# The pass over the memory tokens as 68 units within the mixer's block, around the first tile's front; the sample's loads sent at once

**Trace summary.** One profiled execution on the slowest core, in us unless ns is written; L12 is line 12 of the kernel. 1 busy time (PEld: TensorE's weight loads), 2 busy tenths in 40 slices (PEclk: granted clock), 3 DMA queues, 4 the chain that ended last, 5 costly groups with the idle time before them and its releaser, 6 DMA issues. The chain is left out here.

```text
span 3276.8 us, 72012 instructions
## 1 busy us (share of the span) xinstructions
PE 3045.2 (93%) x31012; PEld 2669.1 (81%) x31012; DVE 1650.7 (50%) x2521; ACT 930.3 (28%) x1779; POOL 325.5 (10%) x332
## 2 busy tenths in 40 slices
PE   5999999999999999795898999999889999789998
PEld 4999999989999999554777888878777888578876
DVE  7576544566424444233666666666555322344443
ACT  3477533452212222001232323232223111211111
POOL 5000000000000000201232322323210000000000
PEclk9999999999999999897999999999999999899999
DMA  5011222331265222534233433342243433432221
GB/s 122 28 43 43 86 87 80 111 117 61 69 66 104 95 99 93 198 150 114 70 99 82 109 84 107 78 110 80 67 128 111 128 115 109 185 122 71 103 87 46
DMA packets 394545, 315.85 MB, mean 96 GB/s; under 512 B 88016, under 2 KB 362704, under 8 KB 393264
## 3 DMA queue, kind: packets, MB, share of 16 engines
q1 hardware_dynamic: 372000, 303.25, 31.6%
q0 software_dynamic: 2304, 8.39, 0.6%
q10 hardware_dynamic: 19984, 0.35, 0.4%
HBM read 191.78 MB, written 120.15 MB: 95 GB/s over the span
## 5 line engine op out<-in xcount | busy, mean ns | idle before, releaser
L1116 PE MATMUL in_ps<-in_hT_high,in_w_high 128*128 128x420 f32 x2080 | 752.6, 362 | 7.6 <-POOL in_hT_low L501 7.6
L1116 PE MATMUL in_ps<-in_hT_high,in_w_low 128*128 128x420 f32 x2080 | 736.2, 354 | 0.0
L1116 PE MATMUL in_ps<-in_hT_low,in_w_high 128*128 128x420 f32 x2080 | 736.0, 354 | 0.0
L1116 PEld LDWEIGHTS in_ps<-in_hT_high,in_w_high 128*128 128x128 f32 x2080 | 392.9, 189 | 33.2 <-issue 21.6
L1116 PEld LDWEIGHTS in_ps<-in_hT_low,in_w_high 128*128 128x128 f32 x2080 | 392.2, 189 | 13.0 <-issue 6.4
L1116 PEld LDWEIGHTS in_ps<-in_hT_high,in_w_low 128*128 128x128 f32 x2080 | 392.5, 189 | 7.3
L2879 PE MATMUL mixo_ps<-mixo_w_high,mixo_y_high 128*128 128x512 f32 x512 | 160.4, 395 | 2.3 <-DVE mixo_w_low L2848 2.3
L2879 PE MATMUL mixo_ps<-mixo_w_low,mixo_y_high 128*128 128x512 f32 x512 | 161.7, 396 | 0.0
L2879 PE MATMUL mixo_ps<-mixo_w_high,mixo_y_low 128*128 128x512 f32 x512 | 160.7, 395 | 0.0
L1765 ACT ACTIVATE mixp_tu_inv<-mixp_ps 128x512 f32<-128x512 f32 (+1 forms) x170 | 94.3, 555 | 203.8 <-PE mixp_ps L1867 202.6
L830 DVE SCALAR_TENSOR_TENSOR in_outs<-in_th,in_ps 128x416 f32<-128x416 f32 x100 | 58.2, 585 | 175.8 <-ACT in_th L557 175.8
(11 more groups left out here) (491 smaller groups left out, 5758.8 us busy)
## 6 DMA issues: line engine op xcount, KB each, us to landing
pc<-in_outs SPq DMA_DIRECT2D x270, 208.0 KB, 2.0
in_w_tile<-in_w_in_dram SPq DMA_DIRECT2D x52, 512.0 KB, 3.9
mixp_rw_in<-pc SPq DMA_DIRECT2D x16, 1024.0 KB, 5.9
mixo_y_in<-yt SPq DMA_DIRECT2D x16, 1024.0 KB, 6.2
mixp_hg_in<-pc SPq DMA_DIRECT2D x16, 768.0 KB, 4.6
pc<-in_full SPq DMA_DIRECT2D x8, 1040.0 KB, 6.2
in_x_in<-in_x_prompt_dram SPq DMA_DIRECT2D x16, 512.0 KB, 3.8
mixp_kr<-pc SPq DMA_DIRECT2D x32, 256.0 KB, 2.9
```

The costliest lines, as they stand in the source:

```text
L1116: last = pe.matmul(o, left(a, k), right(b, k), start=p is passes[0], stop=p is passes[-1])
```

**Timings so far.**

- median of 3 runs: 3278.24 us (3275.75 to 3278.87)
- profiled execution: its own time, its span: 3278.53 us, 3276.8 us
- mean granted TensorE clock: 0.977
- PE / PEld busy over the span: 93% / 81%
- DVE / ACT / POOL busy: 50% / 28% / 10%
- projection's last matmuls to memory pass's end, 1330 to 1479 us: PE busy 128.99 of 149.00 us, clock 0.93
- mixer's start and its front alone, 1479 to 1535 us: PE busy 22.78 of 56.00 us, clock 0.60
- prompt tiles, 1535 to 2350 us: PE busy 745.26 of 815.00 us, clock 0.99
- the sample's front, 2350 to 2382 us: PE busy 23.64 of 32.00 us, clock 0.84
- mixer's end, 2382 to 2456 us: PE busy 61.31 of 74.00 us, clock 0.97
- output pass's start, 2456 to 2493 us: PE busy 34.09 of 37.00 us, clock 0.87

**Task.**

```python
def mem_kv(mem, g, w_k, w_v):                      # mem (1, 256, 1024), weights 1024 x 1024
    m = rms_norm(mem, g)
    k = jnp.matmul(m, w_k).reshape(Bsz, MEM_LEN, MEM_HEADS, MEM_HEAD_DIM)
    v = jnp.matmul(m, w_v).reshape(Bsz, MEM_LEN, MEM_HEADS, MEM_HEAD_DIM)
    return k, v

def cross_attn(h, mk, mv, w_q, w_o):
    q = jnp.matmul(h, w_q).reshape(Bsz, T, MEM_HEADS, MEM_HEAD_DIM)
    s = jnp.einsum('bthd,bmhd->bhtm', q, mk).astype(jnp.float32) * (MEM_HEAD_DIM ** -0.5)
    p = jax.nn.softmax(s, axis=-1).astype(mv.dtype)
    o = jnp.einsum('bhtm,bmhd->bthd', p, mv).reshape(Bsz, T, D_MODEL)
    return jnp.matmul(o.astype(h.dtype), w_o)

# mixer and output projection, per layer
p = jnp.matmul(rms_norm(x, g_pre[l]), w_in[l])     # then RG-LRU, RWKV-7, SSD and HGRN2 on its columns
y = jnp.matmul(jnp.concatenate([ya, yb, yc, yd], axis=-1), w_out[l])
x = x + rms_norm(y, g_post[l])
mk, mv = mem_kv(mem_prompt, mem_g[l], mem_w_k[l], mem_w_v[l])   # returned too
```

**Change tried.**

`memory_pass` goes. Its work is cut into 68 units, each of one PSUM bank (of two, in turn) that PE fills and ScalarE empties; they run inside the mixer's block, around and between the steps of the front of tile 0: units 0 to 7 ahead of it, 8 to 19 between its steps, 20 to 67 behind it and ahead of the body of tile 0. The raw memory is turned, with its gain put on in the emptying; the root of the mean square is put on the rows of k and v instead, also in the emptying. One ring of eight slots takes w_k, w_v, w_q and w_o in turn, and k, v, qk and vo leave through two staging rows that ScalarE sends. Tile 0's first set of loads is sent at once and early, so are the sample's two sets. The output pass loads both tiles of y ahead of both of x, and VectorE splits the first y after a quarter of the weight's low parts.

```diff
@@ constants: identity made first, with a semaphore of its own
+        ident = self.masks["ident"]
...
+        pool.sem_inc(self.ident_made, 1)
...
@@ mixer_pass: buffers, the list of units
+        MT = MEM_LEN // P
+        memT = placed(nc, f"{tag}_memT", [P, KT, MEM_LEN], F32, top)
+        wqT = [placed(nc, f"{tag}_wqT{j}", [P, KT, P], F32, top + 4 * j * KT * P) for j in range(2)]
+        kvT = placed(nc, f"{tag}_kvT", [P, 2, KT, MEM_LEN], F32, top + 4 * KT * MEM_LEN)
+        ring = placed(nc, f"{tag}_ring", [P, KT, D_MODEL], F32, top + 12 * KT * MEM_LEN)
+        stage = placed(nc, f"{tag}_stage", [P, 2, D_MODEL], F32, top + 12 * KT * MEM_LEN + 4 * KT * D_MODEL)
+        mem_gain = [bv[:, 0, KT * k:KT * k + KT] for k in range(2)]
+        mem_rstd = bv[:, 1, 0:MT]
+        mem_in, mem_link, mem_scaled = sem("mem_in"), sem("mem_link"), sem("mem_scaled")
+        slot_in = [sem(f"slot_in{c}") for c in range(KT)]
+        slots_read, filled, emptied = sem("slots_read"), sem("filled"), sem("emptied")
+        staged_out = [sem(f"staged_out{j}") for j in range(2)]
+        pool_link = sem("pool_link")
+
+        units = [("memT", m, half) for m in range(MT) for half in range(2)]
+        units += [("kv", (0, m), half) for m in range(MT) for half in range(2)]
+        units += [("kvT", (0, 0), 0), ("kvT", (0, 0), 1), ("kv", (1, 0), 0), ("kvT", (0, 1), 0), ("kvT", (0, 1), 1),
+                  ("kv", (1, 0), 1), ("kv", (1, 1), 0), ("kvT", (1, 0), 0), ("kvT", (1, 0), 1), ("kv", (1, 1), 1),
+                  ("kvT", (1, 1), 0), ("kvT", (1, 1), 1), ("wqT", 0, 0), ("wqT", 0, 1)]
+        for t in range(1, KT):
+            units += [("wqT", t, 0), ("wqT", t, 1), ("qk", t - 1, 0), ("qk", t - 1, 1)]
+        units += [("qk", KT - 1, 0), ("qk", KT - 1, 1)]
+        units += [("vo", t, half) for t in range(KT) for half in range(2)]
+        unit_at = {u: n for n, u in enumerate(units)}
+        staged = [("kv", (a, m)) for a in range(2) for m in range(MT)] + [("qk", t) for t in range(KT)] + [("vo", t) for t in range(KT)]
+        UNIT_BANKS = (1, 2)
+        first_of = lambda kind, what: unit_at[kind, what, 0]
+
         in_loaded = [sem(f"in_loaded{j}") for j in range(NB)]
         loaded = [sem(f"loaded{j}") for j in range(NB)]
@@ mixer_pass, sync engine
+            def at_once(parts, arrived):
+
+                for dst, src in parts:
+                    sync.dma_start(dst, src).then_inc(arrived, 16)
+
...
             def sample_in():
...
-                one_by_one(parts, in_loaded[j], n * 16 * IN_LOADS)
+                at_once(parts, in_loaded[j])
...
             def sample_rest():
...
-                one_by_one(parts, loaded[j], n * 16 * LOADS)
+                at_once(parts, loaded[j])
...
-            load_in(0, 0, 0)
+            def load_slot(use, c):
+
+                if use == 3:
+                    sync.wait_ge(filled, unit_at["wqT", c, 1] + 1)
+                elif use and c == KT - 1:
+                    sync.wait_ge(filled, unit_at["kv", (use - 1, MT - 1), 1] + 1)
+                elif use:
+                    sync.wait_ge(slots_read, (KT - 1) * (use - 1) + c + 1)
+                sync.dma_start(ring[:, c, :], mem_weights[use][0, c * P:(c + 1) * P, :]).then_inc(slot_in[c], 16)
+
+            sync.sem_clear(range(over[0].num, over[-1].num + 1))
+            sync.dma_start(stage[:, :, :], mem_prompt[0, :, :].rearrange("(m p) d -> p m d", p=P)).then_inc(mem_in, 16)
+            for dst, g in zip(mem_gain, mem_gains):
+                sync.dma_start(dst, g.rearrange("a (k p) -> p (a k)", p=P)).then_inc(mem_in, 16)
+            for c in range(KT):
+                load_slot(0, c)
+            constants.load(sync)
+            load_in(0, 0, 0, at_once)
+            for c in range(KT):
+                load_slot(1, c)
             load(0, 0, 0)
             load_in(1, 1, 0)
             load(1, 1, 0)
+            for use in (2, 3):
+                for c in range(KT):
+                    load_slot(use, c)
...
             sample_rest()
+            for j in range(2):
+                sync.wait_ge(staged_out[j], 16 * (len(staged) // 2))
             one_by_one(ahead, ahead_in, 0)
@@ mixer_pass, scalar engine
+            def memory(first, count):
+
+                for n in range(first, first + count):
+                    name, k, half = units[n]
+                    src = ps[:, UNIT_BANKS[n % 2], :]
+                    of = lambda x: x.rearrange("p (k t) -> p k t", t=P)
+                    act.wait_ge(filled, n + 1)
+                    if name == "memT":
+                        for c in range(4 * half, 4 * half + 4):
+                            last = act.activation(memT[:, c, k * P:(k + 1) * P], of(src)[:, c % 4, :], ACT.Identity, scale=mem_gain[0][:, c:c + 1])
+                    elif name == "kvT":
+                        a, m = k
+                        last = act.activation(kvT[:, a, 4 * half:4 * half + 4, m * P:(m + 1) * P], of(src), ACT.Copy)
+                    elif name == "wqT":
+                        last = act.activation(wqT[k % 2][:, 4 * half:4 * half + 4, :], of(src), ACT.Copy)
+                    else:
+                        o = staged.index((name, k))
+                        if o < 2:
+                            act.wait_ge(filled, first_of("kv", (0, 0)))
+                        else:
+                            act.wait_ge(staged_out[o % 2], 16 * (o // 2))
+                        dst = stage[:, o % 2, half * BANK:(half + 1) * BANK]
+                        if name == "kv":
+                            last = act.activation(dst, src, ACT.Identity, scale=mem_rstd[:, k[1]:k[1] + 1])
+                        elif name == "qk":
+                            last = act.activation(dst, src, ACT.Identity, scale=mem_gain[1][:, k:k + 1])
+                        else:
+                            last = act.activation(dst, src, ACT.Copy)
+                    last.then_inc(emptied, 1)
+                    if name in ("kv", "qk", "vo") and half:
+                        act.wait_ge(emptied, n + 1)
+                        dst = folded[0][k, :, :] if name == "qk" else folded[1][k, :, :] if name == "vo" else \
+                            mem_out[k[0]][0, 0].rearrange("(m p) h d -> p m (h d)", p=P)[:, k[1], :]
+                        act.dma_start(dst, stage[:, o % 2, :]).then_inc(staged_out[o % 2], 16)
+
+            act.wait_ge(mem_in, 48)
+            memory(0, 4)
+            for m in range(MT):
+                act.activation(kvT[:, m, 0:4, :].rearrange("p k t -> p (k t)"), stage[:, m, :], ACT.Square, accum_out=mem_rstd[:, m:m + 1]).then_inc(mem_link, 1)
+            act.wait_ge(mem_link, MT)
+            act.activation(mem_rstd, mem_rstd, ACT.Ln, scale=1.0 / D_MODEL, bias=eps[:, 1:2]).then_inc(mem_link, 1)
+            act.wait_ge(mem_link, MT + 1)
+            act.activation(mem_rstd, mem_rstd, ACT.Exp, scale=-0.5).then_inc(mem_link, 1)
+            act.wait_ge(mem_link, MT + 2)
+            act.wait_ge(mem_scaled, 1)
...
             def front():
+                memory(4, 4)
+                act.wait_ge(constants.made, 1)
                 front_ssd()
+                memory(8, 2)
                 front_b_tok()
+                memory(10, 5)
                 front_square()
+                memory(15, 1)
                 front_norm_ln()
                 front_norm_exp()
+                memory(16, len(units) - 16)
@@ mixer_pass, tensor engine
-            pe.wait_ge(constants.made, 1)
-            pe.wait_ge(constants.loaded, 16 * len(constants.loads))
...
-            turn_states(lambda k: constants.turn[:, k, :, :], 0)
-            pe.wait_ge(states_set, 1)
+            def memory(first, count):
+
+                for n in range(first, first + count):
+                    name, k, half = units[n]
+                    bank = UNIT_BANKS[n % 2]
+                    four = lambda t: ps[:, bank, (t % 4) * P:(t % 4 + 1) * P]
+                    ts = range(4 * half, 4 * half + 4)
+                    cols = slice(half * BANK, (half + 1) * BANK)
+                    if n >= 2:
+                        pe.wait_ge(emptied, n - 1)
+                    if name == "memT":
+                        pe.wait_ge(mem_in, 48)
+                        for t in ts:
+                            last = pe.transpose(four(t), stage[:, k, t * P:(t + 1) * P], ident[:, :])
+                    elif name == "kv":
+                        a, m = k
+                        pe.wait_ge(emptied, first_of("kv", (0, 0)))
+                        for t in range(KT):
+                            pe.wait_ge(slot_in[t], 16 * (a + 1))
+                            last = mm(ps[:, bank, :], memT[:, t, m * P:(m + 1) * P], ring[:, t, cols], t == 0, t == KT - 1)
+                            if m == MT - 1 and half and t < KT - 1:
+                                last.then_inc(slots_read, 1)
+                    elif name == "kvT":
+                        a, m = k
```

(177 more changed lines are left out.)

**Forecast.** PE was taken to bound the stretch from the projection to tile 0's body, multiplying or waiting. Gains of 32 us there, 9 us from the sample's loads and 2 us in the output pass sum to 43 of 3278: 3235 us, range 3222 to 3256.

**After the run.** Run time went down by 1.1%.

The changed kernel takes 3242.89 us (median of 4 runs, 3236.81 to 3244.26), the kernel before 3276.99 us beside it (median of 4 runs): ratio 0.9894, 95% interval 0.9877 to 0.9911, so 1.1% faster, about 34 us. The profiled execution took 3244.26 us, its span is 3242.5 us, and the mean granted clock is 0.984.

What follows compares the result with a forecast made beforehand.

Steps and rivals of the forecast that it cites:

- The memory's products stay, what surrounds them goes: Memory pass to tile 0's body: dense PE work stays; border (6.45 us), load wait (17.64 us) and slow front shrink.
- The front laid between the units of the memory's work is worth its own time: Tile 0's front, laid between memory units: of 56.6 us from 1478.2 to 1534.8, about 14 us are full-clock PE work.
- I take back about 10 us: Ahead of the loop: uncovered front waits, two banks, k's wait at the start and w_q's queueing cost about 10 us.
- 42 us that could go: From the memory pass's end to tile 0's body: some 42 of 56.6 us could go, before the take-back.
- four small ones: Take-back: short units not covering front waits, only two banks, k waiting at the start, w_q behind three serial load sets.
- The sample's loads at once, 9 us: Sample's front: sending its loads at once removes a 7.09 us wait and most slow clock behind it, 9 us.
- The output pass's new order, perhaps 2 us: Start of the output pass: the reordered start gives perhaps 2 us.
- The way to the other side: Memory's 68 units: each shows emptying (at least 0.60 us) plus 0.3 us hand-over, 61 us; ends near 3286 us; slower 0.04.

Runs made afterwards that it cites:

- second trace: The changed kernel with no edit, run again on a second chip beside the one with both weights first: 3244.63 us, ratio 0.991 to the kernel before.
- other three kernels: The changed kernel with w_q's loads ahead of tile 1's (3239.84 us), with the sample's loads one by one (3261.13 us), with both weights ahead of tile 1's (3227.27 us).

**Why the prediction was right, and which terms were mis-sized.**

The prediction was 3235 us, 43 us off; the measured time is 3242.9 us, 34 us off, in its range and by the mechanism that it named. The main cause: the first tile's front no longer stands alone, behind a block's border and a wait for its loads, between the memory's products and the loop; the body of tile 0 starts 23.2 us earlier (1511.47 us for 1534.62 us). The sample's loads, sent at once, give another 11.0 us. By the traces the sum is 20.5 us in the stretch from PE's first operation on the memory to the body of tile 0, 2.6 us ahead of it, 11.0 us from there to the output pass and 0.3 us in that pass's start; forecast were 32, nothing, 9 and 2 us. In the order of the prediction:

- **The memory's products stay, what surrounds them goes: right.** The block's border (6.45 us) and the wait for six serial loads (17.64 us) are gone, and the clock from the projection's end to the body of tile 0 is 0.92 for 0.84. The 2.6 us were not forecast: PE's wait at the projection's end is 10.3 us for 12.7 us.
- **The front laid between the units of the memory's work is worth its own time: right, and larger than it seemed after the result.** The forecast counted the front's 50 us as only about 14 us of work at full clock. With the front put behind the units, and nothing else put back, the kernel took 17.7 us longer (3257.5 us for 3239.8 us, w_q's loads sent earlier in both). That front began at clock 1.00 and still took 33.2 us, with PE busy for 21.3 us: PE stood in waits for VectorE and ScalarE, and behind the first 8 us the clock was 0.59. The border and the loads alone don't explain the gain.
- **"I take back about 10 us" of the 42 us that could go: this term was mis-sized; 32 us were forecast ahead of the loop and 20.5 came, so what was given back is 21.5 us.** The take-back named the right culprit, w_q behind the serial sets of loads of the first two tiles, as one of four small ones. It alone was an 11.0 us wait, with the clock at 0.60 in the 10.6 us behind it. With the loads of w_q and w_o ahead of the second tile's sets, the body of tile 0 came 14.9 us sooner, counted from the memory's first turn, and the kernel took 3227.3 us for 3244.6 us on the same chip; the stretch was then 161.3 us, 31.7 us less than in the trace from before the change, which was not taken beside it, and close to the 32 us of the forecast. The forecast had priced the sets at about 17.7 us each, but had let them run beside PE's work and not compared when the queue gets to w_q (1432.29 us) with when PE does (1425.4 us, the end of the product before the wait).
- **The sample's loads at once, 9 us: right.** From the body of tile 0 to the output pass the changed kernel is 11.0 us shorter; with those loads one by one again the wait was back (6.73 us), the sums took 3.75 us for 2.05 us, and the kernel was 0.75% faster than before, where the whole change is 1.1%. The size is rough: the intervals of these two ratios overlap.
- **The output pass's new order, perhaps 2 us: too much, 0.3 us.** From its first product to the prompt's first it takes 11.91 us for 12.20 us. The sample's products ahead of it take 9.8 us, and the prompt's first product still waits 2.15 us for VectorE (before 2.28 us), now for the low part of y and not of the weight. This was read from the traces and not tried alone.
- **The way to the other side, that the emptying of each of 68 units would show, 61 us in all: it did not come.** PE's waits on ScalarE's emptying ahead of the loop are some 10 us, 0.3 to 1.7 us each; two banks in turn cover most of the 0.6 to 0.7 us that one emptying takes.

The clock is told by the rows alone: the front behind the units starts at 1.00 and falls to 0.59, with PE idle for 11.9 of 33.2 us; TensorE's two levels are 2.4 and 1.2 GHz. The Trainium skill, page "TensorE: Matmul & The Clock Gate", part 1, says that half rate is the default and activity releases it. These rows agree, and in the first trace of the changed kernel the same steps, laid between the memory's products, ran at 1.00 (2.02 us for the sums); in its second trace the clock fell for some 6 us among them, as the last section shows.

SyncE sent w_q at 1432.29 us, 11 us after the last slot had been read (1421 us), since its sequencer stood at the waits between the second tile's loads. The Trainium skill, page "DMA: Bandwidth & Descriptors", section on the anatomy of one DMA, says that a semaphore wait happens on the issuing sequencer before dispatch. The trace agrees, and changing the order of the loads alone took PE's 11.1 us wait for w_q away.

**What to carry to other kernels.**

A chain of short dependent steps that stands alone can cost more than its waits: here TensorE was idle for 11.9 of 33.2 us, and the clock was 0.59 over the last 25.2 us, so that the chain's own products took longer. Look for dense independent work next to it and lay the steps between. When loads move onto one queue, write down for each when the queue gets to it and when its reader does; a serial set of loads in between counts with its whole length.

**What the runs showed of the hardware that was not expected.**

The front alone took 32 to 33 us whether TensorE's clock was low or full at its start. Before the change it took 32.4 us without its wait for loads, with a clock of 0.50 up to its sums; put behind the memory's units it took 33.2 us, with a clock of 1.00 in its first 8 us and of 0.59 in the other 25.2 us, of which PE was busy for 16.79 us.

Nor did dense products around these steps hold the clock each time. The first unit of v follows the front's first steps; in the first and in the second trace of the changed kernel, with the same code and the same wait ahead of it, it was:

```profile
1383.09 7.13 PE L1988 MATMUL mixp_ps<-mixp_ring,mixp_memT 128*128 128x512 f32 x16 [1.33 <-ACT mixp_kvT L1844]
...
1383.86 9.96 PE L1988 MATMUL mixp_ps<-mixp_ring,mixp_memT 128*128 128x512 f32 x16 [1.33 <-ACT mixp_kvT L1844]
```

The granted clock from 1384 to 1390 us was 1.00 in the first and 0.53 in the second. In the other three kernels with the front between units this unit took 8.55 to 10.00 us, at a clock of 0.50 to 0.72 in these 6 us, so the first trace is the exception; what decides it is not shown.
